# TensorE starts the tap sums of two channel-block pairs, in other PSUM banks, and squares are added in pairs

## The edit

The first three taps that were VectorE's are TensorE's now in the third pair too, and with that the banks of sums and gates are laid out anew. The products of `pe_taps` stand at other places in TensorE's order: for the last pair, both calls stand ahead of `project(1, 0)`. In layer norm the squares go to eight buffers, are added in pairs (three by GpSimd, the last by VectorE) and then summed by four groups of columns, where there were eight; `spread` is one product of 512 columns, where there were four of 128; all the rest of the memory's values (`slab_xs`) follows the means. ScalarE's splits of the first `pw2` weights stand earlier, and the end has four stores, where there were five.

```diff
-PE_TAPS = (0, 0, 0, 5)
+PE_TAPS = (0, 0, 3, 5)
...
-STAT_TAP, COLUMN_TAP, KEYS_TAP = 3, 4, 13
+STAT_TAP, COLUMN_TAP, KEYS_TAP = 3, 4, 11
...
         def conv_bank(i, s):
-            return ms[:, 3 * s] if i < 3 else ms[:, 1 + s]
+            return ms[:, 1 + s] if i == 2 else ms[:, 3 * s]
+
+        def gate_bank(i, s):
+            return ms[:, 1 + s] if i < 3 else ms[:, 3 * s]
...
-            for a, b in ((2, 4), (4, 6), (0, 2), (6, 7), (7, 8)):
+            for a, b in ((2, 4), (4, 6), (6, 8), (0, 2)):
...
-            add_taps(2, {2: [18], 4: [19], 6: [20], 9: [21], 11: [22]})
             g.wait_ge(m_hi, 1)
             g.tensor_tensor(M[1], mem_raw[:], f32(M[0]), ALU.subtract).then_inc(m_lo, 1)
+            add_taps(2, {2: [18], 4: [19], 6: [20], 9: [21], 11: [22]})
             add_taps(3, {1: [23], 3: [24], 4: [25], 5: [26], 7: [27]})
-            slabs(pw2["slab"], gq["slab"] + AHEAD)
+            slab(Pos(pw2["slab"]))
+            for n, k in enumerate((0, 2, 4)):
+                g.wait_ge(csq_done, k + 2)
+                g.tensor_tensor(lsq[k], lsq[k], lsq[k + 1], ALU.add).then_inc(cpair_done, 1)
+            slabs(pw2["slab"] + 1, gq["slab"] + AHEAD)
...
-                for t in range(QB):
-                    m = pe.matmul(bank[:, t * P:t * P + P], inv_d[:], diag[:, t * P:t * P + P], start=True, stop=True,
-                                  skip_group_check=True)
-                m.then_inc(row_done, 1)
+                pe.matmul(bank, inv_d[:], diag, start=True, stop=True).then_inc(row_done, 1)
...
             project(0, 0)
+            pe_taps(2, 0)
             project(0, 1)
+            pe_taps(2, 1)
             pair(3)
+            pe_taps(3, 0)
+            pe_taps(3, 1)
             project(1, 0)
-            pe_taps(0)
-            pe_taps(1)
             project(1, 1)
             memory_turn()
...
             slab_xs(Pos(memkv["slab"] + 4), Pos(memkv["blk"] + 4), M, 2)
-            slab_xs(Pos(memkv["slab"] + 6), Pos(memkv["blk"] + 6), M, 1)
             mean(6)
             mean(7).then_inc(mean_done, 1)
-            for k in range(8):
-                pe.wait_ge(csq_done, k + 1)
-                if k == 0:
-                    clear_columns(ms[:, 3])
-                columns(sqb[:, k % 2], ms[:, 3], False, k == 7).then_inc(cvar_done, 1)
-            spread(1, ln_diag, ms[:, 1])
-            slab_xs(Pos(memkv["slab"] + 6), Pos(memkv["blk"] + 6), M, 1, 1)
+            slab_xs(Pos(memkv["slab"] + 6), Pos(memkv["blk"] + 6), M, 2)
+            clear_columns(ms[:, 3])
+            for n, k in enumerate((0, 2, 4)):
+                pe.wait_ge(cpair_done, n + 1)
+                columns(lsq[k], ms[:, 3], False, False)
+            pe.wait_ge(clast_done, 1)
+            columns(lsq[6], ms[:, 3], False, True).then_inc(cvar_done, 1)
+            spread(1, ln_diag, ms[:, 0])
...
             tap_products(1, ...
-                          7: memory_high, 9: lambda: sigmoid(2, 1), 11: lambda: projected(0, 0, 4)})
+                          7: memory_high, 8: lambda: diagonals(2, 0), 9: lambda: sigmoid(2, 1), 10: lambda: diagonals(2, 1), 11: lambda: projected(0, 0, 4)})
...
             memory_values(0)
+            next_w(Pos(28 - AHEAD))
+            next_w(Pos(29 - AHEAD))
             act.wait_ge(proj_stored[1], 16)
             for k in range(8):
                 act.wait_ge(centred, k + 1)
-                if k >= 2:
-                    act.wait_ge(cvar_done, k - 1)
-                act.activation(sqb[:, k % 2], big[:, k], ACT.Square).then_inc(csq_done, 1)
-            next_w(Pos(28 - AHEAD))
+                act.activation(lsq[k], big[:, k], ACT.Square).then_inc(csq_done, 1)
+            memory_values(1)
+            next_w(Pos(30 - AHEAD))
+            next_w(Pos(31 - AHEAD))
...
-                if n == 0 and i == 3:
-                    v.wait_ge(pe_tap_done, s + 1)
+                if n == 0 and i >= 2:
+                    v.wait_ge(pe_tap_done, 2 * i + s - 3)
...
-            v.wait_ge(cvar_done, 8)
+            v.wait_ge(csq_done, 8)
+            tt(lsq[6], lsq[6], lsq[7], ALU.add).then_inc(clast_done, 1)
+            v.wait_ge(cvar_done, 1)
```

More of the change, by code:

```diff
@@ L247, in build @@
                    T[:, 2, 0:3 * P], T[:, 3, 0:3 * P], T[:, 0, :], T[:, 1, :])
-        x_diag, ln_diag, fin_diag, var_diag, end_diag = T[:, 0], T[:, 0], T[:, 2], T[:, 3], T[:, 2]
+        x_diag, ln_diag, fin_diag, var_diag, end_diag = T[:, 0], T[:, 1], T[:, 2], T[:, 3], T[:, 2]
+        lsq = (T[:, 0], T[:, 1], T[:, 2], T[:, 3], U[:, 0], U[:, 1], sqb[:, 0], sqb[:, 1])
         dt_i = mybir.dt.int32
@@ L301, in build @@
         u_done, conv_done = sem("u_done"), sem("conv_done")
-        mean_done, centred, csq_done, cvar_done, normed = (
-            sem("mean_done"), sem("centred"), sem("csq_done"), sem("cvar_done"), sem("normed"))
+        mean_done, centred, csq_done, cvar_done, cpair_done, clast_done, normed = (
+            sem("mean_done"), sem("centred"), sem("csq_done"), sem("cvar_done"), sem("cpair_done"), sem("clast_done"), sem("normed"))
         gm_done, hg_done = sem("gated"), sem("h_gated")
@@ L433, in _ @@
                 q.dma_start(o_v[:, a:b], h[:, a:b]).then_inc(stored, 16)
-            q.wait_ge(stored, 80)
+            q.wait_ge(stored, 64)
         @block.gpsimd
@@ L574, in slab_ws, with slab_xs @@
                         hook()
-            def slab_xs(sp_, bp, x, tiles, first=0):
+            def slab_xs(sp_, bp, x, tiles):
                 pe.wait_ge(w_lo_done, sp_.at(2))
-                for t in range(first, first + tiles):
+                for t in range(tiles):
                     b = free_bank(bp, t)
@@ L654, in memory_turn @@
                 pe.wait_ge(mrstd_done, 1)
-                pe.wait_ge(conv_done, conv_end(2, 0))
+                pe.wait_ge(conv_done, conv_end(2))
                 for t in range(2):
-                    m = pe.matmul(ms[:, 0, t:t + 1], U[:, 0, t * P:t * P + P], inv_d[:, 0:1], start=True, stop=True, skip_group_check=True)
+                    m = pe.matmul(ms[:, 2, t:t + 1], U[:, 0, t * P:t * P + P], inv_d[:, 0:1], start=True, stop=True, skip_group_check=True)
                 m.then_inc(mturned, 1)
@@ L689, in x_columns, with pe_taps @@
                 columns(acc_sq, ms[:, 1]).then_inc(stat_x, 1)
[L691 to L696, removed]
+            def pe_taps(i, s):
+                pe.wait_ge(u_done, 2 * i + s + 1)
+                pe.wait_ge(diag_done, (s + 1) * PE_TAPS[i] + (i - 2) * 2 * PE_TAPS[2])
+                for n in range(PE_TAPS[i]):
+                    m = pe.matmul(conv_bank(i, s), pe_diag(s, n), u_of(2 * i + s, TAPS - PE_TAPS[i] + n), start=(n == 0),
+                                  stop=(n == PE_TAPS[i] - 1))
                 m.then_inc(pe_tap_done, 1)
@@ L718, in mean @@
                 pe.wait_ge(conv_done, conv_end(k // 2, k % 2))
-                return pe.matmul(ms[:, 0, :], inv_d[:], big[:, k], start=(k == 0), stop=(k == 7), skip_group_check=True)
+                return pe.matmul(ms[:, 1, :], inv_d[:], big[:, k], start=(k == 0), stop=(k == 7), skip_group_check=True)
             pe.wait_ge(mcol_done, 1)
+            pe.wait_ge(conv_done, conv_end(2))
             for k in range(6):
@@ L1053, in projected, with diagonals @@
                     act.dma_start(proj_hbm[l], proj_sb[:]).then_inc(proj_stored[l], 16)
-            def diagonals(s):
+            def diagonals(i, s):
                 act.wait_ge(row_done, 1)
-                for n in range(PE_TAPS[3]):
-                    t = TAPS - PE_TAPS[3] + n
-                    act.activation(pe_diag(s, n), ident[:], ACT.Copy, scale=col("w_dw", 8 * t + 6 + s)).then_inc(diag_done, 1)
+                if i == 3:
+                    act.wait_ge(pe_tap_done, s + 1)
+                for n in range(PE_TAPS[i]):
+                    t = TAPS - PE_TAPS[i] + n
+                    act.activation(pe_diag(s, n), ident[:], ACT.Copy, scale=col("w_dw", 8 * t + 2 * i + s)).then_inc(diag_done, 1)
             def memory_gain(a):
@@ L1095, in _ @@
             tap_products(2, {2: [18], 4: [19], 6: [20], 9: [21], 11: [22]},
-                         {1: lambda: diagonals(0), 3: lambda: diagonals(1), 5: lambda: sigmoid(3, 0), 10: lambda: sigmoid(3, 1),
+                         {1: lambda: diagonals(3, 0), 3: lambda: diagonals(3, 1), 5: lambda: sigmoid(3, 0), 10: lambda: sigmoid(3, 1),
                           12: lambda: projected(1, 0, 4)})
@@ L1117, in _ @@
                 act.activation(b_hi[:, k], U[:, k % 2], ACT.Copy).then_inc(hi_done, 1)
[L1118 to L1121, removed]
             def add_and_prep(at, X, gain, split_at=None, bp0=None):
                 for k in range(8):
-                    next_of(at, k)
+                    if at is not pw2 or k:
+                        next_of(at, k)
                     prep(k, X, gain, at, lambda: wait_evac(act, Pos(at["blk"]), k))
@@ L1474, in out_a @@
                 b = bp.slot(4, 2 * s)
```

(14 more changed lines are left out.)

## What the kernel has to compute

```python
def conformer_conv(hn, w_pw1, b_pw1, w_dw, b_dw, ln_g, ln_b, w_pw2, b_pw2):
    u = hn @ w_pw1 + b_pw1
    a, g = jnp.split(u, 2, axis=-1)
    u = a * jax.nn.sigmoid(g)
    kern = w_dw[:, None, :].astype(u.dtype)
    u = lax.conv_general_dilated(
        u, kern, window_strides=(1,), padding=((CONV_WIDTH - 1, 0),),   # CONV_WIDTH = 31
        dimension_numbers=("NWC", "WIO", "NWC"),
        feature_group_count=D_MODEL) + b_dw
    u = layernorm(u, ln_g, ln_b)
    u = jax.nn.silu(u)
    return u @ w_pw2 + b_pw2
...
def layernorm(x, g, b):
    mu = jnp.mean(xf, axis=-1, keepdims=True)
    xc = xf - mu
    var = jnp.mean(xc * xc, axis=-1, keepdims=True)
    y = xc * lax.rsqrt(var + EPS)
```

## Where the time went without the edit

| | |
|---|---|
| median of 3 runs | 2151.6 us (2148.28 to 2153.28) |
| the profiled execution's own time | 2150.27 us, span 2148.5 us |
| TensorE (PE) | 2103.2 us busy, 98% of the span, granted clock 0.991 |
| VectorE (DVE) | 1010.2 us busy, 47% |
| ScalarE (ACT) | 802.7 us busy, 37% |
| GpSimd (POOL) | 932.8 us busy, 43% |
| 30 to 120 us | DVE busy 27.75, 29.56 and 30.00 of each 30 us |
| 120 to 150 us | PE busy 25.28 of 30 us, clock 0.89; DVE 30.00 |
| 180 to 200 us | PE busy 16.27 of 20 us, clock 0.62 and 0.67; DVE 6.77 |

### Its profile

One profiled execution on the slowest core, in us unless ns is written; L12 is line 12 of the kernel. 1 busy time (PEld: TensorE's weight loads), 2 busy tenths in 40 slices (PEclk: granted clock), 3 DMA queues, 4 the chain that ended last, 5 costly groups with the idle time before them and its releaser, 6 DMA issues.

```text
span 2148.5 us, 27006 instructions
## 1 busy us (share of the span) xinstructions
PE 2103.2 (98%) x10144; PEld 1723.6 (80%) x10144; DVE 1010.2 (47%) x1584; ACT 802.7 (37%) x1230; POOL 932.8 (43%) x432
## 2 busy tenths in 40 slices
PE   8998999999999999999999999999999999999998
PEld 6777888888888876888888887878867888888886
DVE  7996522132355546442231355573454466254462
ACT  6655422222343148332222355352244343232232
POOL 5983444444444420354444442444442444444442
PEclk9998999999999999999999999999999999999999
DMA  4331332222222221332222221322211222223221
GB/s 191 128 118 59 127 128 98 98 98 82 95 97 99 100 81 43 112 118 98 98 98 92 94 89 59 104 79 98 98 59 60 96 93 98 106 81 108 85 98 59
DMA packets 32348, 205.32 MB, mean 96 GB/s; under 512 B 4464, under 2 KB 4592, under 8 KB 9216
## 3 DMA queue, kind: packets, MB, share of 16 engines
q1 hardware_dynamic: 31968, 199.87, 26.4%
q10 hardware_dynamic: 288, 4.19, 0.5%
HBM read 197.73 MB, written 6.32 MB: 95 GB/s over the span
## 4 chain that ended last, share of the span: by engine, by line
issue 40%; PE 36%; POOL 18%; DVE 3%; ACT 1%; POOLq 0%; DMA 0%; DVEq 0%; ACTq 0%
POOL w_lo L455 16%; PE gp L555 12%; PE gp L557 11%; PE gp L556 11%; DVE ms L1393 2%; POOL pool_sum L478 1%; ACT sqb L1035 0%; PE gp L870 0%; PE gp L810 0%; DMA raw<-w_hbm 0%; PE gp L788 0%; ACT w_hi L955 0%; POOL b_lo L495 0%; POOLq L454 0%; PE ms L799 0%
## 5 line engine op out<-in xcount | busy, mean ns | idle before, releaser
L455 POOL TENSOR_TENSOR w_lo<-raw,w_hi 128x1024 fp32r<-128x1024 f32 x350 | 847.3, 2424 | 1118.4 <-ACT w_hi L955 1101.0
L555 PE MATMUL gp<-a_hi,w_hi 128*128 128x512 f32 x1440 | 564.5, 392 | 10.9 <-DVE a_lo L1393 10.0
L556 PE MATMUL gp<-a_lo,w_hi 128*128 128x512 f32 x1440 | 561.2, 390 | 0.0
L557 PE MATMUL gp<-a_hi,w_lo 128*128 128x512 f32 x1440 | 561.2, 390 | 0.0
L955 ACT ACTIVATE w_hi<-raw 128x1024 fp32r<-128x1024 f32 x349 | 366.2, 1052 | 512.3 <-PE gp L557 496.4
L556 PE MATMUL gp<-b_lo,w_hi 128*128 128x512 f32 (+1 forms) x1216 | 470.3, 387 | 0.0
L555 PE MATMUL gp<-b_hi,w_hi 128*128 128x512 f32 x1184 | 463.7, 392 | 2.5 <-DVE b_lo L1390 2.2
L557 PE MATMUL gp<-b_hi,w_lo 128*128 128x512 f32 x1184 | 461.2, 389 | 0.0
L555 PEld LDWEIGHTS gp<-a_hi,w_hi 128*128 128x128 f32 x1440 | 271.0, 188 | 68.9 <-issue 10.8
L556 PEld LDWEIGHTS gp<-a_lo,w_hi 128*128 128x128 f32 x1440 | 270.9, 188 | 56.8 <-issue 1.0
L557 PEld LDWEIGHTS gp<-a_hi,w_lo 128*128 128x128 f32 x1440 | 270.9, 188 | 56.8
(11 more groups left out here) (299 smaller groups left out, 1921.7 us busy)
## 6 DMA issues: line engine op xcount, KB each, us to landing
raw<-w_hbm SPq DMA_DIRECT2D x176, 1024.0 KB, 4.8
proj_scratch<-kT ACTq DMA_DIRECT2D x2, 2048.0 KB, 6.8
fbias<-negc_scratch SPq DMA_DIRECT2D x16, 256.0 KB, 3.5
h<-x_hbm SPq DMA_DIRECT2D x4, 512.0 KB, 7.1
u_pad<-proj_scratch SPq DMA_DIRECT2D x1, 2048.0 KB, 11.1
big<-proj_scratch SPq DMA_DIRECT2D x1, 2048.0 KB, 8.7
out_hbm<-h SPq DMA_DIRECT2D x3, 512.0 KB, 2.7
mem_raw<-mem_hbm SPq DMA_DIRECT2D x1, 1024.0 KB, 12.2
```

The lines of the kernel that those rows point to most:

```text
L455: g.tensor_tensor(at(w_lo), src, f32(at(w_hi)), ALU.subtract).then_inc(w_lo_done, 1)
L555: pe.matmul(o, wh, xh, start=start, stop=False)
L556: pe.matmul(o, wh, xl, start=False, stop=False)
L557: return pe.matmul(o, wl, xh, start=False, stop=stop)
```

## Measured

Run time stayed within half a per cent, up by 0.32%.

The changed kernel took 2157.39 us (median of 7 runs, 2155.66 to 2158.03), beside 2151.81 us (2148.28 to 2153.28) for the kernel before on the same chip. The ratio is 1.0032, with a 95% interval of 1.0022 to 1.0041: slower by about 0.3%. The span of the profiled execution is 2156.1 us, where it was 2148.5 us.

A forecast was written before the change was run, and what follows sets the result against it. VectorE's taps were taken to set the pace up to 175 us, layer norm's chain to 200 us, then TensorE. Terms +11 - 8 - 1 were summed as about +1 us, giving 2152.5 us, between 2146 and 2158.

The forecast's parts named there:

- The last pair starts about 11 us late: Third pair's end: project(1, 0) waits behind the last pair's taps, ends near 149 us, GpSimd's last addition near 154.5 us: +11 us.
- half clock after the idling: Last pair's five taps on TensorE: ten records take 4.3 us, perhaps 6.4 us at half clock after idling.
- The 4 us of taps taken from VectorE are not gained: Third pair: six taps at 0.66 us each leave VectorE, 4 us, but it then waits for GpSimd's last addition.
- Layer norm gives back some 8 us: After the convolution: paired squares, fewer columns and the memory's tile moved ahead save some 8 us, allowing for TensorE's half clock.
- two counts from the convolution's end: Layer norm: column sums after 11.5 us instead of 14.5 us, first low part after 17 us instead of 24.2 us.
- One store fewer is worth about 1 us: Kernel's end: one store fewer behind the last rows saves about 1 us.
- Sum +11 - 8 - 1: Whole kernel: late last pair, layer norm and store together give about +1 us; chance of within 0.2% is 0.55.
- The way to the faster side: Tap products not held behind project(1, 0): six taps and layer norm both count, 2139 us; chance of faster 0.22.

## Looking back

### Why the prediction was right in its mechanism and wrong in its sum

The main cause of the measured slowdown is the order of TensorE's program: the small projection of the second layer was put behind the last pair's taps, the taps wait for that pair's second gate (the gated activation that VectorE makes), and a weight split of ScalarE waits for the projection, with the last tap products of the third pair behind it. Putting the projection between the two blocks' taps, and nothing else, took the time from 2157.4 to 2144.1 us; putting it behind the taps in the kernel before, and nothing else, took that from 2151.8 to 2162.8 us.

- *The last pair starts about 11 us late, since the projection ends near 149 us and GpSimd's last addition near 154.5 us.* Right. The projection ended at 149.8 us, the addition at 155.4 us, and the last pair started 11.65 us late. The time that was allowed for half clock after the idling came too: the ten tap records took 6.4 us after 7.04 us of idling.
- *The 4 us of taps taken from VectorE are not gained.* Right. With these taps given back to VectorE the time was 2157.3 us, the same.
- *Layer norm gives back some 8 us.* Wrong, and this is the step that failed: a term whose direction was right and whose size was not. From the convolution's end to the first `pw2` result it was 36.6 us before and 34.7 us after, 1.9 us less, and 2.6 us less by the first result of the feed-forward layer. It was 34.7 us too with the projection put between the taps, so this does not hang on the order. The forecast had two counts from the convolution's end, 11.5 us instead of 14.5 us to the column sums and 17 us instead of 24.2 us to the first low part of the activations. The second contains the first, so together they are 7.2 us, from which half clock could only take: 8 us does not follow from them. Measured were 12.6 us and 21.3 us. The 6.1 us between 8 and 1.9 us are 0.8 us of this counting and three pieces: 2.1 us for GpSimd, 2.1 us in the chain itself and 1.1 us at half clock.
- *GpSimd.* VectorE's two diagonal blocks took 2.87 us instead of 0.48 us, because the same change lets GpSimd split three weights just then, which the forecast does not name. With two of these splits put later the blocks took 0.48 us again, the rows that wait for them began 2.1 us sooner after the convolution's end and the first `pw2` result 2.8 us, and the time fell by 3.2 us, to 2154.2 us. In the kernel before, 1.2 us of the 24.2 us had been such a wait as well, of the first low part for GpSimd.
- *The chain itself.* The column sums came 1.1 us later than forecast. From them to the first low part the forecast left 5.5 us; with GpSimd out of the way it measured 6.6 us, and the rows of the kernel before give 6.5 us when its two waits, for the memory's last tile and for GpSimd, are left out. The change does not shorten this part: TensorE's row product took 2.05 us before and 2.08 us after, at a granted clock of 0.50 both times.
- *TensorE's clock.* TensorE waited 3.6 us for the diagonal blocks, made the row product, waited 3.3 us, and then took up `pw2` at half clock: granted 0.50 from 207.97 to 213.60 us, and 1.00 after that. Before, the memory's last tile kept it busy from 192.5 to 197.2 us, 2.2 us of idling followed, and `pw2` ran at 0.50 from 199.35 to 202.40 us. From the first `pw2` product to the first result it took 13.2 us, where it took 12.1 us. The means, which lie within the 12.6 us, took 2.8 us to the first centred block instead of 2.1 us: TensorE had idled for 3.55 us and was granted 0.58, where it had been busy and was granted 1.00. These pieces, of about 1 us each, are read from the traces; no run took them apart.
- *One store fewer is worth about 1 us.* The size is right: from the end of the last rows to the end of the span it was 5.2 us before and 4.4 us after, and no run changed the stores alone.
- *Sum +11 - 8 - 1, about +1 us, most likely no change.* The terms add to +2 us. The measured sum is +5.6 us by the medians and +7.6 us by the two profiled executions; with the 2.6 us that layer norm gave in place of 8 the same sum is +7.4 us. The time lies just inside the range of 2146 to 2158 us, but it is a slowdown clear of the spread of the runs (ratio 1.0022 to 1.0041), to which the forecast had given a chance of 0.23.
- *The way to the faster side: were the projection not in the way, the six taps and layer norm would both count, 2139 us.* With the projection between the taps the time was 2144.1 us. The six taps counted there, but by 2.0 us at the convolution's end and not by 4, since VectorE still waited 1.2 us for GpSimd's last addition; and layer norm gave no more than in the changed kernel, with 2.88 us for its diagonals.

The Trainium skill, page "SBUF — State Buffer", section "Who interferes with whom", says of VectorE's `tensor_scalar` in its two-port mode and any GpSimd instruction that whoever comes first holds the shared port pair for the whole instruction and the other is blocked. The traces agree: the two diagonal blocks took 0.574 us and 2.378 us, each ended 0.09 us after a low part of GpSimd's, and both took 0.28 us once GpSimd was idle. With the projection between the taps, and with the third pair's taps given back to VectorE, which both leave these splits in place, the four blocks took 0.59 to 2.38 us and ended 0.08 us after a low part. Whether the instruction ran in its two-port mode no row shows.

### What to carry to other kernels

A small product with free operands is better put into the gap in front of a product that must wait, and not behind it: on an engine that works in program order the wait is handed to all that needs the small product, here through two more engines and back (13.3 us for one line). When work is taken off a chain, ask what the other engines will do in the freed time: earlier splits on GpSimd held VectorE for 2.4 us here, and a TensorE that had idled longer ran the next stage at half clock for 5.6 us instead of 3.1 us. When two savings lie on one chain, count the chain once, to its last step. And work taken from an engine counts only where that engine's next wait is not the one that ends last: six taps fewer changed nothing in the changed order.

### What the runs showed of the hardware that was not expected

One product of 512 columns for the rows took hardly less than four of 128: at the end of the kernel two such rows took 3.65 us after the change and 3.75 us before it, and the row of layer norm took 2.08 us and 2.05 us (granted clock 0.50 to 0.54 in all four). VectorE's block of 128x128 from SBUF to SBUF, 0.28 us by itself, took 2.378 us while GpSimd split a weight. A subtraction of VectorE's with both inputs in SBUF (a low part of the activations, 0.69 us by itself) was held as well: it took 1.88 us in the kernel before, 1.64 us with the two splits put later and 2.05 us with the order alone changed, and each time it ended 0.55 us after GpSimd's low part.
